# Reciprocal root in two norms of a hybrid decoder trunk: square root on ScalarE and reciprocal on VectorE, in place of logarithm and exponential

**Profiler page.** One profiled execution on the slowest core, in us unless ns is written; L12 is line 12 of the kernel. 1 busy time (PEld: TensorE's weight loads), 2 busy tenths in 40 slices (PEclk: granted clock), 3 DMA queues, 4 the chain that ended last, 5 costly groups with the idle time before them and its releaser, 6 DMA issues.

```text
span 1181.5 us, 19675 instructions
## 1 busy us (share of the span) xinstructions
PE 1155.3 (98%) x7828; PEld 916.4 (78%) x7828; DVE 861.1 (73%) x1419; ACT 521.7 (44%) x864; POOL 493.3 (42%) x336
## 2 busy tenths in 40 slices
PE   6999999999999999999999999999999999999998
PEld 4797787887788778888768777878777878788887
DVE  4697898957488687888847589988746887777242
ACT  5554326754444344433244642456453444444321
POOL 0143451343364443545416344323425645445451
PEclk9999999999999999999999999999999999999999
DMA  9632221141323535762715222212313433455322
GB/s 353 244 128 72 74 73 55 54 141 56 107 66 83 133 96 167 272 242 107 250 36 179 90 65 75 79 54 72 115 64 98 108 91 109 118 214 217 104 72 72
DMA packets 63451, 141.88 MB, mean 120 GB/s; under 512 B 29440, under 2 KB 31744, under 8 KB 62592
## 3 DMA queue, kind: packets, MB, share of 16 engines
q1 hardware_dynamic: 54016, 137.48, 35.0%
q10 hardware_dynamic: 9344, 3.15, 1.1%
HBM read 127.76 MB, written 10.49 MB: 117 GB/s over the span
## 4 chain that ended last, share of the span: by engine, by line
PE 86%; DVE 8%; issue 2%; ACT 2%; DMA 1%; SPq 1%; POOL 0%; DVEq 0%; ACTq 0%
PE bank L1681 24%; PE bank L1683 24%; PE bank L1682 24%; PE bank L1824 2%; PE bank L1834 1%; PE bank L1848 1%; PE bank L1876 1%; DVE arena L1471 1%; DMA arena<-in_wada 1%; PE bank L1841 1%; PE bank L1947 1%; DVE stat L1413 1%; PE bank L1920 1%; DVE arena L1416 1%; DVE arena L1177 1%
## 5 line engine op out<-in xcount | busy, mean ns | idle before, releaser
L732 POOL TENSOR_TENSOR w_lo<-raw,w_hi 128x512 fp32r<-128x512 f32 (+1 forms) x166 | 245.4, 1478 | 667.5 <-ACT w_hi L766 667.4
L1681 PE MATMUL bank<-h_hi,w_hi 128*128 128x512 f32 x896 | 362.9, 405 | 0.0
L1683 PE MATMUL bank<-h_hi,w_lo 128*128 128x512 f32 x896 | 349.4, 390 | 0.0
L1682 PE MATMUL bank<-h_lo,w_hi 128*128 128x512 f32 x896 | 349.2, 390 | 0.0
L766 ACT ACTIVATE w_hi<-raw 128x1024 fp32r<-128x1024 f32 (+2 forms) x170 | 178.4, 1052 | 242.7 <-PE bank L1683 157.4
L733 POOL TENSOR_TENSOR w_lo<-raw,w_hi 128x512 fp32r<-128x512 f32 (+2 forms) x166 | 255.5, 1539 | 0.0
L1681 PEld LDWEIGHTS bank<-h_hi,w_hi 128*128 128x128 f32 x896 | 168.2, 188 | 42.9 <-issue 8.7
L1682 PEld LDWEIGHTS bank<-h_lo,w_hi 128*128 128x128 f32 x896 | 168.4, 188 | 38.1 <-issue 4.8
L1683 PEld LDWEIGHTS bank<-h_hi,w_lo 128*128 128x128 f32 x896 | 168.2, 188 | 35.7
L1681 PE MATMUL bank<-w_hi,h_hi 128*128 128x512 f32 (+1 forms) x256 | 97.2, 380 | 1.9 <-POOL w_lo L733 0.9
L1682 PE MATMUL bank<-w_lo,h_hi 128*128 128x512 f32 (+1 forms) x256 | 94.9, 371 | 0.0
(11 more groups left out here) (285 smaller groups left out, 1660.8 us busy)
## 6 DMA issues: line engine op xcount, KB each, us to landing
raw<-in_wfull SPq DMA_DIRECT2D x170, 512.0 KB, 4.0
arena<-in_wada SPq DMA_DIRECT2D x48, 512.0 KB, 4.8
x_scratch<-xm SPq DMA_DIRECT2D x2, 2048.0 KB, 9.4
arena<-x_scratch SPq DMA_DIRECT2D x2, 2048.0 KB, 10.3
arena<-in_x SPq DMA_DIRECT2D x4, 512.0 KB, 6.3
arena<-in_s5m SPq DMA_DIRECT2D x2, 1024.0 KB, 6.2
u_scratch<-arena ACTq DMA_DIRECT2D x4, 512.0 KB, 4.7
arena<-u_scratch SPq DMA_DIRECT2D x8, 256.0 KB, 3.3
```

What stands on the lines that cost most here:

```text
L732: nc.gpsimd.tensor_tensor(lo[:, :half], raw_chunk(n)[:, :half], hi[:, :half].bitcast(F32), ALU.subtract)
L1681: mm(out_, a_hi, b_hi, start=first, stop=False)
L1682: mm(out_, a_hi, b_lo, start=False, stop=False)
L1683: return mm(out_, a_lo, b_hi, start=False, stop=last)
```

**Timings so far.**

| what | before |
| --- | --- |
| median of 3 runs | 1185.37 us (1183.3 to 1186.43) |
| the profiled execution | 1183.32 us, span 1181.5 us |
| TensorE (PE) busy | 1155.3 us, 98% of the span |
| VectorE (DVE) busy | 861.1 us, 73% |
| ScalarE (ACT) busy | 521.7 us, 44% |
| GpSimd (POOL) busy | 493.3 us, 42% |
| chain that ended last | PE 86%, DVE 8%, issue 2%, ACT 2% |

**Computes.**

```python
def rms_norm(x, g):
    x32 = x.astype(jnp.float32)
    r = lax.rsqrt(jnp.mean(x32 * x32, axis=-1, keepdims=True) + EPS)
    return (x32 * r).astype(x.dtype) * g

def hgrn2_mixer(q, fz, i, lb, onorm_g):          # the recurrence: 4 heads of 128
    ...
    o = o.transpose(1, 0, 3, 2, 4).reshape(B, S, HG_HEADS, HG_DIM).astype(q.dtype)
    o = rms_norm(o, onorm_g)
    return o.reshape(B, S, W)

def hybrid_layer(x, c, ...):
    h = rms_norm(x, norm_g) * (1.0 + scale) + shift
    proj = h @ w_in
    ...
    ya = hgrn2_mixer(hg_q, hg_f, hg_i, lb, hg_onorm_g) * jax.nn.silu(hg_g)
    yb = dsa_mixer(...) * jax.nn.silu(at_g)
    yc = s5_mixer(...) * jax.nn.silu(s5_g)
    yd = jnp.einsum('bsnw,nwd->bsnd', jnp.stack([ya, yb, yc], axis=2), w_branch)
    gates = jax.nn.sigmoid(merge_g).reshape(B, S, N_BRANCH, D)
    return x + gate * (jnp.einsum('bsnd,bsnd->bsd', gates, yd) @ w_out)
```

**Change tried.** The factor's second step moves from ScalarE (Exp of -0.5 times the logarithm) to VectorE (reciprocal of the root), in the second layer's norm (one 128x512 tile) and in the recurrence's norm (two tiles a group, eight in all). VectorE does each reciprocal in place and waits for it before the multiplication; the semaphores r_ready and hr_ready go. The first layer's own input norm and the norms of q and k stay with Ln and Exp.

```diff
                 elif kind == "hs":
                     if quarter == 3:
-                        nc.scalar.activation(stat[:, 70:71], eps, ACT.Ln)
+                        nc.scalar.activation(stat[:, 70:71], eps, ACT.Sqrt)
...
                     if quarter == 3:
                         src = wait_full(act, ("hs", l))
-                        nc.scalar.activation(rb, src[:], ACT.Ln, scale=1.0 / D, bias=eps).then_inc(read(("hs", l)), 1)
-                        wait_read(act, ("hs", l))
-                        nc.scalar.activation(rb, rb, ACT.Exp, scale=-0.5).then_inc(r_ready, 1)
+                        nc.scalar.activation(rb, src[:], ACT.Sqrt, scale=1.0 / D, bias=eps).then_inc(read(("hs", l)), 1)
...
                     if part == 11:
                         for i in range(2):
                             src = wait_full(act, (step, i))
-                            nc.scalar.activation(rstd[:, 2 * g + i], src[:], ACT.Ln, scale=1.0 / HD, bias=eps
+                            nc.scalar.activation(rstd[:, 2 * g + i], src[:], ACT.Sqrt, scale=1.0 / HD, bias=eps
                                                  ).then_inc(read((step, i)), 1)
-                        for i in range(2):
-                            wait_read(act, (step, i))
-                            nc.scalar.activation(rstd[:, 2 * g + i], rstd[:, 2 * g + i], ACT.Exp, scale=-0.5
-                                                 ).then_inc(hr_ready, 1)
...
                 if kind == "hk":
                     b = step[2]
-                    wait_read(dve, ('hs', 0)) if l == 0 else dve.wait_ge(r_ready, l)
+                    wait_read(dve, ('hs', l))
+                    if l and b == 0:
+                        then_wait(v.reciprocal(rb, rb))
...
                     if part == 12:
                         for i in range(2):
                             key = (("hg", l, g, 10), i)
                             src = wait_full(dve, key)
-                            dve.wait_ge(hr_ready, 2 * tail_no(l, g) + i + 1)
+                            wait_read(dve, (("hg", l, g, 11), i))
+                            then_wait(v.reciprocal(rstd[:, 2 * g + i], rstd[:, 2 * g + i]))
                             v.scalar_tensor_tensor(hq[:, 2 * g + i], src[:], vec[:, l, V_ONORM:V_ONORM + 1],
                                                    rstd[:, 2 * g + i], ALU.mult, ALU.mult).then_inc(read(key), 1)
```

More of the change, by code:

```diff
@@ L523, in program @@
         s5_small, wm_ready = sem("s5_small"), sem("wm_ready")
-        sq_ready, r_ready, t_ready, hhi_done, h_ready = (
-            sem("sq_ready"), sem("r_ready"), sem("t_ready"), sem("hhi_done"), sem("h_ready"))
+        sq_ready, t_ready, hhi_done, h_ready = (
+            sem("sq_ready"), sem("t_ready"), sem("hhi_done"), sem("h_ready"))
         tm_roped = sem("tm_roped")
@@ L531, in program @@
         hf_ready, qk_ready, tot_ready, td_ready = sem("hf_ready"), sem("qk_ready"), sem("tot_ready"), sem("td_ready")
-        st_ready, hsq_ready, hr_ready, ya_ready = sem("st_ready"), sem("hsq_ready"), sem("hr_ready"), sem("ya_ready")
+        st_ready, hsq_ready, ya_ready = sem("st_ready"), sem("hsq_ready"), sem("ya_ready")
         sig_ready, prod_ready, y_hi_done, y_done = (
```

**Forecast.** TensorE, busy 98% of the span, was taken as the bound. Layer norm 1.4 us plus 2 x 6.7 us for the layers' tails gave 14.8 us on 1185.4; predicted 1200 us, between 1194 and 1206.

**After the run.** The edit cost 1.9% of the run time.

The changed kernel took 1207.49 us (median of 4 runs, 1205.36 to 1210.04) against 1184.69 us before: a ratio of 1.019 with a 95% interval of 1.0175 to 1.0204, so 22.8 us slower. The profiled execution took 1210.04 us, the highest of the four.

What follows compares the result with a forecast made beforehand.

Steps and rivals of the forecast that it cites:

- the wait behind the reciprocals: TensorE's stand at group 1's qT transposes: about 6 us plus part of group 0's 1 to 2 us, taken as 6.7 us a layer.
- The price of the reciprocal: VectorE's reciprocal of a 128x512 tile, estimated from 4 and 32 columns: 6.25 ns a column, about 3.35 us.
- The other side: Wide reciprocal at about a 0.7 us multiplication's pace: tails hidden, layer boundary gains 1.2 us, 1184.2 us; within 0.3% had chance 0.07.
- The layer norm's step: Norm between the layers: reciprocal of 3.35 us replaces table load and Exp, 1.91 us; about 1.4 us more.
- The place: TensorE's transposes in group 1's tail: qT0 waits for the first multiplication to read out its PSUM bank, qT2 for the second.
- group 0's push: Group 0's two reciprocals push up to 1 to 2 us into the rope ahead of group 1's tail.
- What was left out of the sum on purpose: The branch product's later wait for the gate falls into the same delay as the transposes' wait; not counted again.

**Why the prediction missed its range, though the direction and the place were right.**

The main cause: VectorE's reciprocal of a 128x512 float32 tile takes 3.35 us, and the four in the tails of the two head groups of each layer stand in VectorE's queue ahead of work that TensorE needs. With these eight reciprocals cut to 4 columns (the factor's other columns are left as the root) and nothing else undone, the kernel took 1186.68 us in place of 1207.49: 20.8 of the 22.8 us. The prediction had this cause; it forecast 14.8 us because it took the wait behind the reciprocals too short and left out what the lower clock of TensorE costs after the wait.

- **The price of the reciprocal was right.** From 178 ns for 4 columns and 353 ns for 32 the prediction worked out 3.35 us for 512; the trace shows 3.348. The other side, that a wide reciprocal runs at the pace of a 0.7 us multiplication and the change gains 1.2 us, fell with that.
- **The layer norm's step was right, its total in part by luck.** The step from root to multiplication grew by 1.45 us, 1.4 was forecast; with the tails shortened, the rest of the change cost 1.5 us. By the starts of TensorE's instructions this stretch took 1.9 us more. TensorE's wait for the norm grew from 0.93 to 2.37 us, the granted clock fell behind it (0.61 and 0.53 in the two stretches of 2 us from 628), and a second wait of 0.93 us, for GpSimd, was gone. From the first product behind the norm to the 49th it took 12.59 us in place of 12.08 with that second wait in it, so the clock cost about 1.4 us. The forecast had neither of these two, and together they leave only 0.5 us. The kernel before fills most of this wait with products of no use, and there the clock stayed at 1.0.
- **The place was right.** TensorE was forecast to stand at the transposes that take over the PSUM banks of group 1's output. It does, 7.7 us in each layer, 15.4 us in all.
- **The first step that failed is the size of that wait.** The prediction took 6.7 us a layer: 6 us from group 1's two reciprocals and a part of "1 to 2 us" that group 0's two push into the rope (the rotation of the attention's queries, twelve VectorE operations between the two tails, whose output the transposes read). With TensorE's clock kept up by products of no use, the tails took 8.5 us a layer more than before by the starts of the same instructions. That is 3.6 us on the sum of two layers. The mis-sized term is group 0's push: the rope ended 2.7 us later (228.46 in place of 223.74, less the 2.0 us by which this execution started late). Only 0.6 us of that is there when the rope starts (218.47 in place of 215.82). The other 2.0 are the rope's last two operations, which now run beside GpSimd's work on a weight chunk and take 1.66 and 1.77 us in place of 0.69; in the kernel before it was the two y_lo operations that met GpSimd. The rows of VectorE are, from the kernel before and then the changed one:

```profile
212.62 3.27 DVE L1567 TENSOR_TENSOR y_lo<-prod,y_hi 128x512 fp32r<-128x512 f32 x2
215.82 0.68 DVE L1080 TENSOR_TENSOR arena<-arena,sin_t 128x512 f32<-128x512 f32 x1
223.05 0.69 DVE L1087 TENSOR_TENSOR arena<-arena 128x512 f32<-128x512 f32 x1
```

```profile
217.26 1.29 DVE L1564 TENSOR_TENSOR y_lo<-prod,y_hi 128x512 fp32r<-128x512 f32 x2
218.47 0.68 DVE L1074 TENSOR_TENSOR arena<-arena,sin_t 128x512 f32<-128x512 f32 x1
226.69 1.77 DVE L1081 TENSOR_TENSOR arena<-arena 128x512 f32<-128x512 f32 x1
```

With the reciprocals at full width in group 0 only, the rope's last two operations were as slow, and the kernel took 1192.2 us against 1186.68 with all eight cut.
- **The second is a term that the sum lacked: the clock.** TensorE stood 4.71 us and, four transposes later, 2.96 us; the granted clock fell to 0.5 during the first wait, between 232 and 233 us, and came back between 242 and 243. By the first layer's rows that is 10 products at 0.43 us in place of 0.23, 2.0 us, and eight transposes in 1.94 us in place of 1.06, 0.9 us. With products of no use filling both waits the clock stayed at 1.0 and the tails lost 5.1 us less in the trace. The medians differ by 2.4 us (1205.11 in place of 1207.49), which is not clear of the noise. The Trainium skill, "TensorE: Matmul & The Clock Gate", section "Wait — 56ns, not 53.3ns?", gives 426.7 ns from start to start for 512 columns on the cold array and about 216 ns on the warm one; this trace agrees with 0.43 us, and has 0.23 us for the other.
- **What was left out of the sum on purpose was right.** The prediction said that the branch product's later wait for the gate falls into the same delay and is not to be added. With the banks read out ahead of the reciprocals, the transposes started early, the wait moved to just ahead of the branch product, and TensorE's waits came to 15.4 us again: 1210.62 us. So the banks are where TensorE meets the delay, and freeing them alone wins nothing; VectorE's lateness is the cause. In that kernel VectorE has more to do and reaches the gate's product 2.1 us later, so it doesn't show how long the branch product would wait without that.

The sum put right by the trace is 1.9 + 2 x 8.5 + 5.1 = 24.0 us, where the medians show 22.8; 14.8 were forecast. Of the 9.2 us between, 3.6 are the wait, 5.1 the clock and 0.5 the layer norm. The 0.7 us more between the attention and the layer norm are one wait of TensorE for ScalarE, 1.7 us in place of 1.0; what made ScalarE late there is open.

**What to carry to other kernels.**

An engine at 44% that gives work to one at 73% has not relieved anything if the second stands in a queue ahead of the first, and ahead of the engine that sets the time: count the moved work at the new engine's own price per column, and follow what its queue holds next. Where one wait is taken away, look for the next thing that the same late engine holds up; freeing banks moved the wait of 7.7 us a layer and saved nothing. When a wait of several us is forecast for TensorE, add a term for the products that run at the lower clock behind it: here 2.9 and 2.2 us behind the two waits of a layer, in the trace. And when work moves in time, look at what it now runs beside: most of group 0's push came from that.

**What the runs showed of the hardware that was not expected.**

A 128x512 float32 product leaves two records of 0.44 us in the trace, so it takes 0.87 us; ten of them took 8.74 us, and the first kernel meant to fill the waits overshot them for that reason.

TensorE's granted clock can fall behind a short wait too: with the reciprocals at full width in group 0 only, it fell to the lower level behind a wait of 1.53 us in the second layer (0.54 from 812 to 815 us), and stayed at 1.00 behind the same wait in the first.

VectorE's operations with two inputs in SBUF ran slower here while GpSimd worked beside them. In the changed kernel the rope's last two took 1.66 and 1.77 us where the others took 0.69, and the two GpSimd subtractions at the same time 1.56 and 1.73 us in place of 1.29:

```profile
224.39 0.68 DVE L1078 TENSOR_TENSOR arena<-arena,cos_t 128x512 f32<-128x512 f32 x1
225.11 1.66 DVE L1080 TENSOR_TENSOR arena<-arena 128x512 f32<-128x512 f32 x1
...
224.67 1.56 POOL L732 TENSOR_TENSOR w_lo<-raw,w_hi 128x512 fp32r<-128x512 f32 x1 [8.65 <-ACT w_hi L766]
226.19 1.73 POOL L733 TENSOR_TENSOR w_lo<-raw,w_hi 128x512 fp32r<-128x512 f32 x1
```

The Trainium skill, "GPSIMD Engine Reference", section "1. Specifications", says that GpSimd's SBUF interface is shared with VectorE, with contention for instructions of VectorE with two SBUF inputs. These rows agree with it: about 2 us of one chain of rope operations. No experiment was made for it, but with all eight reciprocals cut to 4 columns the rope was nearly over when GpSimd began, and its last two operations took 0.69 us.
